# Moving the one-column sigmoid of the expert loop from the loop's head to between its tenth and eleventh weight copy

**Profiler page.** One profiled execution on the slowest core, in us unless ns is written; L12 is line 12 of the kernel. 1 busy time (PEld: TensorE's weight loads), 2 busy tenths in 40 slices (PEclk: granted clock), 3 DMA queues, 4 the chain that ended last, 5 costly groups with the idle time before them and its releaser, 6 DMA issues.

```text
span 1907.2 us, 24704 instructions
## 1 busy us (share of the span) xinstructions
PE 1721.4 (90%) x7558; PEld 1356.4 (71%) x7558; DVE 1522.4 (80%) x1668; ACT 1230.0 (64%) x1533; POOL 386.8 (20%) x324
## 2 busy tenths in 40 slices
PE   6991779998599999999999999999999999999977
PEld 5870458853377777777777777777777777777746
DVE  2599852212699999999999999999999999999943
ACT  3442542211278787787878778777877877787752
POOL 2691224400211111111111111111111111111100
PEclk9995779999699999999999999999999999999999
DMA  7220002084299999993999769399999999999821
GB/s 281 102 89 0 1 1 88 18 304 165 81 353 377 373 360 367 377 362 101 371 372 362 257 229 354 104 371 372 360 368 378 358 363 377 371 358 368 295 66 44
DMA packets 133552, 491.12 MB, mean 258 GB/s; under 512 B 6676, under 2 KB 7316, under 8 KB 133462
## 3 DMA queue, kind: packets, MB, share of 16 engines
q1 hardware_dynamic: 121094, 445.02, 61.3%
q0 software_dynamic: 11856, 43.52, 8.6%
q10 hardware_dynamic: 576, 2.23, 0.4%
HBM read 464.54 MB, written 26.21 MB: 257 GB/s over the span
## 4 chain that ended last, share of the span: by engine, by line
DVE 39%; issue 29%; PE 23%; ACT 4%; ACTq 2%; DMA 1%; DVEq 1%; POOL 0%; SPq 0%; POOLq 0%
PE ps L1316 20%; DVE UTr L1243 17%; DVE R1r L1243 7%; DVE X L1260 3%; DVE X L1256 2%; DVE X L1255 2%; ACT R2r L891 2%; PE ps L1548 2%; DVE X L1265 1%; DVE Xr L1249 1%; PE ps L1573 1%; DVE R L1015 1%; ACTq L883 1%; ACTq L882 1%; DVE mx L1032 1%
## 5 line engine op out<-in xcount | busy, mean ns | idle before, releaser
L1243 DVE TENSOR_TENSOR UTr<-ring,R2r 128x1024 fp32r<-128x1024 f32 x560 | 650.9, 1218 | 69.0 <-ACT R2r L891 68.2
L1316 PE MATMUL ps<-R2r,R4r 128*128 128x512 f32 x1960 | 639.6, 396 | 5.7 <-DVE UTr L1243 5.7
L891 ACT ACTIVATE R2r<-ring 128x1024 fp32r<-128x1024 f32 x560 | 565.4, 1052 | 50.8 <-PE ps L1316 50.8
L1316 PE MATMUL ps<-UTr,R4r 128*128 128x512 f32 x1120 | 438.2, 391 | 0.0
L1316 PEld LDWEIGHTS ps<-R2r,R4r 128*128 128x128 f32 x1960 | 366.5, 188 | 91.4 <-DVE Xr L1249 11.2
L1316 PE MATMUL ps<-R1r,R4r 128*128 128x512 f32 x1400 | 386.4, 390 | 0.0
L1243 DVE TENSOR_TENSOR R1r<-ring,R1r 128x1024 fp32r<-128x1024 f32 x280 | 329.6, 1217 | 0.4
L1316 PEld LDWEIGHTS ps<-R1r,R4r 128*128 128x128 f32 x1400 | 262.8, 188 | 55.4
L891 ACT ACTIVATE R1r<-ring 128x1024 fp32r<-128x1024 f32 x280 | 283.1, 1047 | 10.8 <-PE ps L1316 10.7
L1316 PEld LDWEIGHTS ps<-UTr,R4r 128*128 128x128 f32 x1120 | 210.8, 188 | 45.3
L627 POOL CAST sel_c<-sel_tab 128x128 fp32r x35 | 88.3, 2524 | 620.9 <-PE ps L1316 620.9
(11 more groups left out here) (238 smaller groups left out, 1742.8 us busy)
## 6 DMA issues: line engine op xcount, KB each, us to landing
ring<-in_w_gate_up SPq DMA_DIRECT2D x128, 2048.0 KB, 11.2
ring<-in_w_down SPq DMA_DIRECT2D x64, 2048.0 KB, 9.8
ring<-in_w_in SPq DMA_DIRECT2D x9, 2048.0 KB, 9.6
ring<-in_w_o SPq DMA_DIRECT2D x2, 2048.0 KB, 8.5
ring<-in_w_ple_gate SPq DMA_DIRECT2D x2, 2048.0 KB, 13.5
X<-in_x SPq DMA_DIRECT2D x4, 512.0 KB, 6.8
ring<-in_w_attn_out SPq DMA_DIRECT2D x1, 2048.0 KB, 7.7
ring<-in_w_conv_out SPq DMA_DIRECT2D x1, 2048.0 KB, 7.7
```

Source lines behind the costliest of these rows:

```text
L891: nc.scalar.activation(w_hi[p % NB], raw_piece(p), ACT.Copy).then_inc(hi_ready, 1)
L1243: nc.vector.tensor_tensor(w_lo[p % NB], raw_piece(p), w_hi[p % NB].bitcast(F32), ALU.subtract).then_inc(lo_ready, 1)
L1316: return nc.tensor.matmul(o, a, b, start=start, stop=stop, **kw)
```

**Timings so far.**

| | before |
|---|---|
| median of three runs | 1910.08 us |
| lowest, highest | 1908.21, 1910.47 us |
| profiled execution, its own time | 1909.04 us |
| span in the profile | 1907.2 us |
| TensorE matmuls busy | 1721.4 us (90%) |
| VectorE busy | 1522.4 us (80%) |
| ScalarE busy | 1230.0 us (64%) |
| `ACT_TABLE_LOAD` at L903 | 35 times, 44.9 us, mean 1283 ns |
| `hi` (L891), 128x1024 | 560 of 1052 ns and 280 of 1047 ns |
| `lo` (L1243), 128x1024 | 560 of 1218 ns and 280 of 1217 ns |

**Task.**

```python
def expert_block(args):
    e, rows = args
    xb = xt[rows]                                   # 128 x 1024
    gu = xb @ w_gu[e] + b_gu[e]                     # 1024 x 2048
    gate = jnp.minimum(gu[:, ::2], SWIGLU_LIMIT)
    lin = jnp.clip(gu[:, 1::2], -SWIGLU_LIMIT, SWIGLU_LIMIT)
    glu = gate * jax.nn.sigmoid(gate * SWIGLU_ALPHA)
    return ((lin + 1.0) * glu) @ w_down[e] + b_down[e]
```

**Modification.** The one-column sigmoid (the first sigmoid of a pass, in front of which the compiled kernel has its table load) is taken from the loop's head and put between `hi(9)` and `hi(10)`. Nothing else differs.

```diff
-                    nc.scalar.activation(gs[:, 1:2], epsc[:, 0:1], ACT.Sigmoid)
                     hi(0, 1, 2, 3, 4, 5)
                     results_out(b)
-                    hi(6, 7, 8, 9, 10, 11, 12, 13)
+                    hi(6, 7, 8, 9)
+                    nc.scalar.activation(gs[:, 1:2], epsc[:, 0:1], ACT.Sigmoid)
+                    hi(10, 11, 12, 13)
                     sig(0)
                     hi(14, 15, 16, 17)
                     h_out(0)
```

**Estimate beforehand.** The prediction took VectorE to pace the expert passes, 37.1 us each. A delay of 0.33 us a pass over 35 passes gives 11.6 us, or 1921.7 us, rounded to 1921 us, range 1911 to 1929.

**Outcome.** Run time went up by 1.3%.

| | before | after |
|---|---|---|
| median | 1909.51 us (4 runs) | 1935.66 us (4 runs, 1934.68 to 1936.44) |
| ratio after / before | | 1.0133, 95% interval 1.0117 to 1.0149 |
| span in the profile | 1907.2 us | 1933.1 us |
| ScalarE busy | 1230.0 us, 1533 instructions | 1263.0 us, 1568 instructions |
| mean granted TensorE clock | 0.96 | 0.961 |

A forecast was written before the change was run, and what follows sets the result against it.

The forecast's parts named there:

- the first one: At the loop's head: without the load and one-column sigmoid, hi(0) and lo(0) start 1.40 us earlier.
- further risk on the slow side: At the loop's head: the table load stays and a second comes in, about 0.6 us a pass, 1931 us.
- The price of one load in the middle: Between hi(9) and hi(10): the 1.40 us follow hi(9), lo(10) starts 0.33 us later against TensorE, 11.6 us over 35 passes.
- the early head buys little: From hi(0) to hi(9): TensorE's gates end the 1.40 us early start; the saving only becomes VectorE's waiting at lo(7) to lo(10).
- strongest way to a faster kernel: At lo(13): load hidden wholly behind the gates, start up to 0.2 us earlier a pass, 7 us in all, 1903 us.

**Why the prediction missed.**

The measured 1935.66 us lies above the predicted range of 1911 to 1929 us; the forecast was 1921 us. The direction was right. The step that failed is the first one: that the load at the loop's head goes away when the sigmoid leaves it.

**Main cause: the change added a load, it did not move one.** In the kernel with the change each pass has one table load in front of the first copy and one in front of the moved sigmoid, 35 and 35, where before there were 35 in all. The kernel became 26.15 us slower (ratio 1.0133). The cause of the new load is the state at the head: a pass comes either from the code ahead of the loop, whose last table load is for the exponential, or from the pass before, which ended with the sigmoid's table. A sigmoid as the first function needs a load there, but so does a copy, since no one table is sure to be there. This account of how the loads are placed is worked out from the kernels run, and they bear it out in both directions. With no one-column sigmoid in the loop the load at the first copy is there as well (35 at that line), and with the sigmoid's table brought in ahead of the loops no load stands at the head at all. The prediction had the two loads as its further risk on the slow side, at about 0.6 us a pass and 1931 us. It gave this too little weight and ended its range below it.

**The price of one load in the middle held.** The prediction said: one load between the tenth and eleventh copy, behind TensorE's gate of the tenth, starts VectorE's eleventh subtraction 0.33 us later, 11.6 us in all. (That sum gives 1921.7 us, which rounds to 1922 and not to 1921; nothing hangs on it.) A kernel with just that load, and none at the head, measured +14.3 us (ratio 1.0075, 1.0058 to 1.0092), and in its trace the subtraction starts 0.34 us later. In the kernel with the change itself this did not happen, as the gate no longer holds the tenth copy there.

**The price of the second load** is the rest, 11 us (1.0133 less 1.0075; 13.3 us by the length of the loop in the two traces, below). With the load at the head ScalarE comes late to the tenth copy, so TensorE's gate holds it no longer, and the middle load and its sigmoid are added to a ScalarE that is already behind. The two loads together start the eleventh subtraction 0.77 us later a pass, where the risk had 0.6. Most of the missing 0.17 us is in these rows of ScalarE before the change (the last `x_hi_out`, `hi(6)` to `hi(9)`, `hi(10)`):

```profile
1033.11 1.03 ACT L877 ACTIVATE R4r<-ps 128x1024 fp32r<-128x1024 f32 x1 [0.28 <-PE ps L1548]
...
1043.16 3.89 ACT L891 ACTIVATE R2r<-ring 128x1024 fp32r<-128x1024 f32 x4
1046.95 1.05 ACT L891 ACTIVATE R1r<-ring 128x1024 fp32r<-128x1024 f32 x1
```

Before, `hi(10)` starts 1.58 us after TensorE's start on piece 4 at 1045.37, and 0.10 us before `hi(9)` ends. After the change it starts 3.11 us behind that start (1058.18 - 1055.07). That is 1.53 us later, not the 1.40 us of load and sigmoid: they fill 1.43 us, and the overlap of 0.10 us between two copies is lost. This is 0.13 of the 0.17 us; no run shows what the rest is. The gap ahead of the head's load is not part of it. It grew from 0.79 to 0.89 us, but the one-column sigmoid behind the load is gone from there, and the first copy starts 3.22 us after `x_hi_out` before the change (1036.33 - 1033.11) and 3.21 us after it.

**That the early head buys little held too.** The prediction said that an early start of the copies is eaten by TensorE's gates. The kernel with no load in the loop at all took 1908.53 us against 1908.03 us of the kernel before (ratio 0.9996, 0.9985 to 1.0008). The prediction's strongest way to a faster kernel, up to 0.2 us a pass, is worth 0.08 us in one pass of that trace, and 3.0 us over all its 35 passes.

**Place, not number.** Two loads in each pass with the second behind the fourteenth copy, where ScalarE waits for VectorE anyway, cost 2.7 us (1.0014, 1.0004 to 1.0024), against 26 us with the second behind the tenth. A second one-column sigmoid without a load, between the tenth and eleventh copy, costs nothing (0.9992, 0.9982 to 1.0002).

Two measures stand beside the times. The first is the time from TensorE's start on piece 4 to VectorE's first activation step (`swiglu(0)`), read in one pass of each trace. For the kernel before it is 1053.33 - 1045.37 us, with this row:

```profile
1053.33 0.68 DVE L1255 TENSOR_SCALAR X<-ps 128x512 f32<-128x512 f32 x1
```

Over the 35 passes of the kernel before it runs from 7.87 to 8.02 us, so a few hundredths in one pass say nothing. The second measure takes all 35 passes together, from the start of the first `x_hi_out` to that of the last. Before the change, and after it:

```profile
513.06 1.02 ACT L877 ACTIVATE R4r<-ps 128x1024 fp32r<-128x1024 f32 x1 [10.89 <-PE ps L1316]
1811.21 1.03 ACT L877 ACTIVATE R4r<-ps 128x1024 fp32r<-128x1024 f32 x1 [0.28 <-PE ps L1548]
```
```profile
512.32 1.02 ACT L877 ACTIVATE R4r<-ps 128x1024 fp32r<-128x1024 f32 x1 [11.03 <-PE ps L1317]
1836.56 1.03 ACT L877 ACTIVATE R4r<-ps 128x1024 fp32r<-128x1024 f32 x1 [0.28 <-PE ps L1549]
```

| kernel | loads in a pass | piece 4 to `swiglu(0)`, one pass | all 35 passes | against before | measured, from the ratio |
|---|---|---|---|---|---|
| before | head | 7.96 us | 1298.15 us | 0 | 0 |
| no load in the loop | none | 7.88 us | 1295.19 us | -3.0 us | -0.8 us |
| second sigmoid, no second load | head | 7.96 us | 1298.17 us | 0.0 us | -1.5 us |
| second load behind the fourteenth copy | head, `sig(0)` | 8.00 us | 1298.37 us | +0.2 us | +2.7 us |
| one load behind the tenth copy | middle | 8.30 us | 1310.98 us | +12.8 us | +14.3 us |
| the change | head, middle | 8.74 us | 1324.24 us | +26.1 us | +25.4 us |

For the two kernels with a load in the middle the loop accounts for the measured difference. The differences of the first four kernels are too small for the measured times to put them in order.

What stays open is the 2.7 us of the kernel with the late load (4.1 us between the medians, 1912.13 and 1908.03). Its loop is only 0.2 us longer, so the load there costs its passes almost nothing, and no run shows where the rest comes from. From the last `x_hi_out` to the end its trace takes 99.2 us, against 96.0 us in that of the kernel before; but the kernel with a second sigmoid and that with no load in the loop take 99.3 us there too, and neither measured slower.

**What to carry to other kernels.**

Before a function is moved away from a loop's head, look at what function then comes first there. This loop is reached with one table and repeated with another, and even a plain copy got a load at its head, while the moved sigmoid kept its own. Count the loads per pass in the program that results before giving them a price. A load cost what it delayed for the engine that sets the pass: in a wait it was nearly free (0.2 us in 35 passes of the trace), and ahead of a copy that the next engine takes at once it was paid (12.8 us alone, 26.1 us with the one at the head).

**What the runs showed of the hardware.**

- The load took 1283 ns in front of a copy, in front of a sigmoid and written by hand, and next to nothing stood between it and its neighbours: in the kernel with the change `hi(9)` ends at 1056.75 us, the load starts at 1056.78 us, and the sigmoid behind it at 1058.07 us. The Trainium skill, "ScalarE: Activation LUTs", section "What ACT_TABLE_LOAD costs", gives 1283 ns and about 1380 ns of drain more for each switch to a different set. The first figure agrees. The drain does not show here, although the table changes: the head's load in the same pass brought in another one, or the sigmoid would have needed no load of its own.
- A load did not wait for what the function behind it waits for. With the second load in front of `sig(0)`, it ran from 1051.95 to 1053.23 us while VectorE's result was outstanding, and `sig(0)` started at 1053.95 us. So it hid in that wait without any one-column sigmoid to bring it in.
